# Attention values with V stationary, in a streaming encoder layer on one core

**Profiler page.** How to read it: one execution, slowest core, us unless ns; L and a number is a source line. 1 busy time by engine, 2 the same in 40 slices (tenths; PEclk the granted TensorE clock), 3 DMA queues, 4 the chain that set the end, 5 groups by cost and what they waited for, 6 DMA issues and landing times.

```text
span 1678.1 us, 23495 instructions
## 1 busy us (share of the span) xinstructions
PE 1610.6 (96%) x10124; PEld 1565.3 (93%) x10124; DVE 767.6 (46%) x984; ACT 283.0 (17%) x513; POOL 558.4 (33%) x282
## 2 busy tenths in 40 slices
PE   7999999999999999999999999999999999999993
PEld 7988888888999999999999999999999999999992
DVE  7655344443222116445534444344443444458556
ACT  5012222223200002122101001010010100113111
POOL 2331213122334434333433434334343343434330
PEclk9999999999999999999999999999999999999996
DMA  6300102000111114121111111111111111111102
GB/s 233 133 28 15 67 14 98 27 26 26 38 38 51 38 51 152 40 76 38 45 44 51 38 51 45 44 51 38 51 45 45 51 39 51 44 46 38 49 15 104
DMA packets 27880, 91.13 MB, mean 54 GB/s; under 512 B 4472, under 2 KB 4480, under 8 KB 27656
## 3 DMA queue, kind: packets, MB, share of 16 engines
q1 hardware_dynamic: 24904, 79.86, 15.3%
q10 hardware_dynamic: 2880, 9.84, 1.6%
HBM read 83.00 MB, written 9.83 MB: 55 GB/s over the span
## 4 chain that ended last, share of the span: by engine, by line
PE 91%; DVE 5%; issue 3%; DMA 1%; ACT 0%; SPq 0%; DVEq 0%
PE ps L515 71%; PE ps L527 4%; PE ps L529 4%; PE ps L528 4%; PE ps L661 3%; PE ps L643 2%; PE ps L620 2%; DVE pt_sb L1186 1%; DMA x_in<-xT 1%; DVE acc L1055 1%; DVE x_res L1418 1%; DVE h_lo L995 1%; DVE rms L1087 0%; DVE rms L1010 0%; PE ps L672 0%
## 5 line engine op out<-in xcount | busy, mean ns | idle before, releaser
L484 POOL TENSOR_TENSOR w_hi<-w_raw,zero 128x1024 fp32r<-128x1024 f32 x122 | 231.1, 1894 | 1057.4 <-PE ps L515 733.7
L515 PE MATMUL ps<-h_hi,w_hi 128*128 128x352 f32 x1536 | 332.8, 325 | 6.5 <-DVE gap L1009 2.9
L515 PE MATMUL ps<-h_hi,w_lo 128*128 128x352 f32 x1536 | 331.1, 323 | 0.0
L515 PE MATMUL ps<-h_lo,w_hi 128*128 128x352 f32 x1536 | 330.7, 323 | 0.0
L486 POOL TENSOR_TENSOR w_lo<-w_raw,w_hi 128x1024 fp32r<-128x1024 f32 x122 | 325.5, 2668 | 9.6
L515 PEld LDWEIGHTS ps<-h_hi,w_hi 128*128 128x128 f32 x1536 | 261.2, 189 | 9.4 <-issue 9.4
L515 PEld LDWEIGHTS ps<-h_hi,w_lo 128*128 128x128 f32 x1536 | 263.8, 188 | 0.0
L515 PEld LDWEIGHTS ps<-h_lo,w_hi 128*128 128x128 f32 x1536 | 260.8, 188 | 0.0
L1302 DVE TENSOR_TENSOR x_res<-ps,x_res 128x1056 f32<-128x1056 f32 x96 | 120.6, 1256 | 148.0 <-PE ps L515 148.0
L527 PE MATMUL ps<-h_hi,w_hi 128*128 128x352 f32 x480 | 160.0, 333 | 10.2 <-DVE w_lo L1037 8.8
L529 PE MATMUL ps<-h_hi,w_lo 128*128 128x352 f32 x480 | 154.7, 322 | 0.0
(11 more groups left out here) (170 smaller groups left out, 1777.5 us busy)
## 6 DMA issues: line engine op xcount, KB each, us to landing
w_raw<-w_stream SPq DMA_DIRECT2D x124, 512.0 KB, 3.6
x_in<-xT SPq DMA_DIRECT2D x8, 528.0 KB, 8.5
x_res<-xT ACTq DMA_DIRECT2D x8, 528.0 KB, 7.8
o_y<-x_res ACTq DMA_DIRECT2D x8, 528.0 KB, 2.9
bias_lines<-bias_line SPq DMA_DIRECT2D x1, 3072.0 KB
bias_sb<-bias_lines SPq DMA_DIRECT2D x4, 640.0 KB, 6.0
o_v<-vT SPq DMA_DIRECT2D x4, 272.0 KB, 2.1
o_k<-kT SPq DMA_DIRECT2D x4, 272.0 KB, 2.5
```

Source lines behind the costliest of these rows:

```text
L484: pool.tensor_tensor(w_hi[k][:], w_raw[k][:], zero[:].broadcast_to([P, KT * P]), ALU.add).then_inc(w_hi_done, 1)
L515: mm = pe.matmul(out[:, c, :], w, x[:, c * CW:(c + 1) * CW], start=first and n == 0, stop=last and n == 2)
```

**Old kernel.**

- median of 3 runs: 1678.16 us (1678.14 to 1678.4)
- the profiled execution: time, span: 1679.86 us, 1678.1 us
- TensorE busy, granted clock: 1610.6 us (96%), 0.99
- VectorE, ScalarE, GpSimd busy: 767.6, 283.0, 558.4 us
- chain that ended last: TensorE 91%, VectorE 5%, issue 3%, DMA 1%
- 105 to 412 us: TensorE, VectorE, ScalarE busy: 287.02, 130.67, 72.58 of 307 us

**Computes.**

```python
def band_attend(q, k, v, q_pos, k_pos, k_valid, rel_bias):
    s = jnp.einsum('bqhd,bkhd->bhqk', q, k).astype(jnp.float32) * (HEAD_DIM ** -0.5)
    rel = jnp.clip(q_pos[:, None] - k_pos[None, :], -REL_CLIP, REL_CLIP) + REL_CLIP
    s = s + rel_bias[:, rel].astype(jnp.float32)[None]
    s = jnp.where(k_valid[None, None, None, :], s, NEG_INF)
    p = jax.nn.softmax(s, axis=-1)
    return jnp.einsum('bhqk,bkhd->bqhd', p.astype(v.dtype), v)
# trunk_layer: z = rmsnorm(x) @ w_in -> u, q, k, v, gates
#   merged = g_pool * (pool_out @ w_pool_proj) + g_attn * (attn_out @ w_attn_proj)
#   x = x + merged @ w_out, then a gated FFN and a gated per-layer projection
```

**Patch.** The values take V (128 keys by 64 columns of one head) as the stationary operand and the transposed probabilities as the moving one, and write output transposed: head 0 to partitions 0 to 63, head 1 to 64 to 127. The transpose of the output and its tile are gone. ScalarE scales the probabilities by the inverse sums in place, ahead of their transposes, and copies the second group of transposes; VectorE copies the first and the third. The blocks of the two heads alternate in the groups. The first and third groups and V's transposes use bank 1, the second group bank 6, with counters by reader.

```diff
+TURN_BANKS = (1, 6, 1)
...
             def transposes(m, g):
-                pe.wait_ge(p_done, 2 * m + 1 + blocks[-1] // nb)
-                pe.wait_ge(turn_read, n - 1)
+                if g == 0:
+                    pe.wait_ge(p_scaled, 2 * m + 2)
...
+                    bank_ready(n)
                 for i, x in enumerate(blocks):
-                    h, b = x // nb, x % nb
+                    h, b = x % 2, x // 2
                     mm = pe.transpose(ps_turn(n)[:, i * P:(i + 1) * P], p_sb[h][:, b * P:(b + 1) * P], ident[:])
...
-            def values(m, h):
+            def values(m):
...
-                        mm = pe.matmul(ps_o[:, cols], pt, v_tok[j % 2][:, t + 1 - nb + b, cols], start=b == 0, stop=b == nb - 1)
+                    if b % 2 == 0:
+                        n = TURN["P", m, b // 2]
+                        pe.wait_ge(turn_read[n.reader], n.count)
+                    for h in range(2):
+                        cols = slice(h * HEAD, (h + 1) * HEAD)
+                        pt = pt_sb[:, (2 * b + h) * P:(2 * b + h + 1) * P]
+                        if t < QT:
+                            mm = pe.matmul(ps_o[cols, :], v_tok[j % 2][:, t + 1 - nb + b, cols], pt, start=b == 0, stop=b == nb - 1)
...
-            def turn_output(m):
-                n = TURN["O", m]
-                pe.wait_ge(o_read, m + 1)
-                pe.wait_ge(turn_read, n - 1)
-                pe.transpose(ps_turn(n)[:, 0:P], o_tok[:], ident[:]).then_inc(turn_done, 1)
...
-            def read_output(m):
...
-                for h in range(2):
-                    c = (2 * m + h) % 4
-                    ins = act.activation(o_tok[0:rows, h * HEAD:(h + 1) * HEAD], ps_o[0:rows, h * HEAD:(h + 1) * HEAD],
-                                         ACT.Copy, scale=rinv[0:rows, c:c + 1])
+            def scaled_p(m, h):
...
+                act.wait_ge(inv_done, n + 1)
+                act.activation(p_sb[h][0:rows, 0:nk], p_sb[h][0:rows, 0:nk], ACT.Copy, scale=rinv[0:rows, c:c + 1]
+                               ).then_inc(p_scaled, 1)
+
+            def copy_transposes(m):
+                if len(groups_of(m)) > 1:
...
+                    act.activation(pt_sb[:, blocks[0] * P:(blocks[-1] + 1) * P], ps_turn(n)[:, 0:len(blocks) * P], ACT.Copy
+                                   ).then_inc(turn_read[n.reader], 1)
...
-            for m in range(OUTS + 2):
-                if m >= 3:
-                    output_hi(m - 3)
-                if m >= 2:
-                    read_output(m - 2)
-                if m < OUTS:
-                    exponentials(m, 0)
-                    exponentials(m, 1)
+            for m in range(OUTS):
+                exponentials(m, 0)
+                exponentials(m, 1)
+                if m >= 1:
+                    output_hi(m - 1)
+                scaled_p(m, 0)
+                scaled_p(m, 1)
+                copy_transposes(m)
...
             for m in range(SLOTS):
-                if 3 <= m:
-                    output_lo(m - 3)
                 if 1 <= m <= OUTS:
                     invert_sum(m - 1, 0)
                     invert_sum(m - 1, 1)
+                if 2 <= m < OUTS + 2:
+                    output_lo(m - 2)
                 slot_chunk(FIRST_CHUNKS + m)
                 if 1 <= m <= OUTS:
-                    for g in range(len(groups_of(m - 1))):
+                    for g in range(0, len(groups_of(m - 1)), 2):
                         read_transposes(m - 1, g)
```

More of the change, by code:

```diff
@@ L173, in groups_of, with __init__, turn @@
     return [range(i, min(n, i + 4)) for i in range(0, n, 4)]
+class Turn:
+    def __init__(self, bank, reader, count, previous):
+        self.bank, self.reader, self.count, self.previous = bank, reader, count, previous
 def slot_turns():
-    turns = {("V", 0, a): a for a in range(VT_PARTS)}
-    n = VT_PARTS
+    turns, last, counts = {}, {}, {"dve": 0, "act": 0}
+    def turn(key, bank, reader):
+        counts[reader] += 1
+        turns[key] = Turn(bank, reader, counts[reader], last.get(bank))
+        last[bank] = turns[key]
+    for a in range(VT_PARTS):
+        turn(("V", 0, a), TURN_BANKS[a % 2], "dve")
     for m in range(SLOTS):
@@ L182, in slot_turns @@
             for g in range(len(groups_of(m - 1))):
-                turns["P", m - 1, g] = n
-                n += 1
+                turn(("P", m - 1, g), TURN_BANKS[g], "act" if g == 1 else "dve")
         if m % OTILES in VT_SLOTS and m // OTILES + 1 < PAIRS:
[L186 to L194, removed]
+            turn(("V", m // OTILES + 1, VT_SLOTS.index(m % OTILES)), TURN_BANKS[0], "dve")
+    return turns
+TURN = slot_turns()
 def build(nc, xT, pT, w_stream, w_group, relr, g_cols, bias_cols, pool_cols, dw_cols, ckT, cv, cpoolT, cconvT,
@@ L243, in build @@
         inv_cnt = fixed("inv_cnt", [PAIRS, PAD])
-        o_tok = fixed("o_tok", [P])
         u_tail = fixed("u_tail", [2 * PAIRS, HIST])
@@ L336, in ps_turn @@
         def ps_turn(n):
-            return bank(1 if n % 2 else 6)
+            return bank(n.bank)
         ps_o = bank(7, P)
@@ L374, in build @@
         chunk_read = sem("chunk_read")
-        turn_done = sem("turn_done")
-        turn_read = sem("turn_read")
+        turn_done = {"dve": sem("turn_done_dve"), "act": sem("turn_done_act")}
+        turn_read = {"dve": sem("turn_read_dve"), "act": sem("turn_read_act")}
+        p_scaled = sem("p_scaled")
         group_loaded = sem("group_loaded")
@@ L425, in load_pair @@
                     sp.wait_ge(s_read, 2 * OTILES * (j - 1))
-                    sp.wait_ge(pv_done, 2 * OTILES * (j - 1))
+                    sp.wait_ge(pv_done, OTILES * (j - 1))
                 sp.dma_start(ck_sb[j % 2][:], ckT[j]).then_inc(pair_loaded[j % 2], 16)
@@ L468, in _ @@
             sp.wait_ge(s_read, 2 * OTILES * (PAIRS - 1))
-            sp.wait_ge(pv_done, 2 * OTILES * (PAIRS - 1))
+            sp.wait_ge(pv_done, OTILES * (PAIRS - 1))
             sp.dma_start(wg_raw[:], w_group).then_inc(group_loaded, 16)
@@ L578, in _, with bank_ready @@
             first_norm(2)
+            def bank_ready(n):
+                if n.previous is not None:
+                    pe.wait_ge(turn_read[n.previous.reader], n.previous.count)
             def turn_value(j, a):
                 n = TURN["V", j, a]
-                if n >= 2:
-                    pe.wait_ge(turn_read, n - 1)
+                bank_ready(n)
                 for i in range(3):
@@ L588, in turn_value @@
                     mm = pe.transpose(ps_turn(n)[0:m, i * P:(i + 1) * P], vT[j % 2][:, b * P:b * P + m], ident[:])
-                mm.then_inc(turn_done, 1)
+                mm.then_inc(turn_done[n.reader], 1)
             for c in range(CH):
@@ L638, in transposes @@
                 blocks = groups_of(m)[g]
-                pe.wait_ge(p_done, 2 * m + 1 + blocks[-1] // nb)
-                pe.wait_ge(turn_read, n - 1)
+                if g == 0:
+                    pe.wait_ge(p_scaled, 2 * m + 2)
+                if n.bank == 0:
+                    pe.wait_ge(chunk_read, FIRST_CHUNKS + m + 2)
+                else:
+                    bank_ready(n)
                 for i, x in enumerate(blocks):
-                    h, b = x // nb, x % nb
+                    h, b = x % 2, x // 2
@@ L643, in transposes @@
                     mm = pe.transpose(ps_turn(n)[:, i * P:(i + 1) * P], p_sb[h][:, b * P:(b + 1) * P], ident[:])
-                mm.then_inc(turn_done, 1)
-            def values(m, h):
+                mm.then_inc(turn_done[n.reader], 1)
+            def values(m):
                 j, t = m // OTILES, m % OTILES
-                cols = slice(h * HEAD, (h + 1) * HEAD)
                 nb = blocks_of(t)
-                if t == 0 and h == 0:
-                    pe.wait_ge(turn_read, TURN["V", j, VT_PARTS - 1] + 1)
-                if h == 0 and m > 0:
+                if t == 0:
+                    v = TURN["V", j, VT_PARTS - 1]
+                    pe.wait_ge(turn_read[v.reader], v.count)
+                if m > 0:
@@ L666, in values @@
-                mm.then_inc(pv_done, 1)
-            def turn_output(m):
-                n = TURN["O", m]
-                pe.wait_ge(o_read, m + 1)
-                pe.wait_ge(turn_read, n - 1)
-                pe.transpose(ps_turn(n)[:, 0:P], o_tok[:], ident[:]).then_inc(turn_done, 1)
+                    if b % 2 == 0:
[6 more added lines that the diff above has]
+                            mm = pe.matmul(ps_o[cols, :], v_tok[j % 2][:, t + 1 - nb + b, cols], pt, start=b == 0, stop=b == nb - 1)
+                        elif b < PAST // P:
+                            mm = pe.matmul(ps_o[cols, 0:NEW], cv_sb[j % 2][:, b, cols], pt[:, 0:NEW], start=b == 0, stop=False)
+                        else:
+                            mm = pe.matmul(ps_o[cols, 0:NEW], v_tok[j % 2][0:NEW, QT, cols], pt[0:NEW, 0:NEW], start=False, stop=True)
@@ L678, in _ @@
                 pe.wait_ge(chunk_read, bank_free(d))
+                if 2 <= m <= OUTS + 1:
```

(71 more changed lines are left out.)

**Forecast.** The prediction took TensorE as the limit in the attention stage. From 1678 us it took 19 for the values and 7 for the output's transpose, giving 1652 us, range 1639 to 1669; faster 0.91, same 0.03, slower 0.06.

**Outcome.** The edit saved 1.4% of the run time.

| | before | after |
|---|---|---|
| median of 4 runs, on one chip | 1678.28 us (1678.14 to 1678.47) | 1654.31 us (1653.74 to 1654.91) |
| the profiled execution: time, span | 1679.86, 1678.1 us | 1653.74, 1651.7 us |
| TensorE busy, granted clock | 1610.6 us, 0.99 | 1585.6 us, 0.991 |
| VectorE, ScalarE busy | 767.6, 283.0 us | 756.6, 327.8 us |

The ratio is 0.9857 (95% interval 0.984 to 0.9874): 24.0 us less, with the clock unchanged.

A forecast was written before the change was run, and what follows sets the result against it.

The forecast's parts named there:

- TensorE sets the time in the attention stage: Attention stage: TensorE is the limit, busy 287 of the 307 us from 105 to 412 us; ScalarE has room.
- the column halves would overlap: Value matmuls: the two heads use different column halves and overlap, as row halves already do; saves 19 us.
- The value record: Value matmuls after the change: 75 ns a record, 1.5 us per full slot, about 34 ns less over 560 records.
- the loads of a 128-column stationary operand paced the old values: Old value matmuls: 117 ns a record from 128-column loads; the sample tile's, loading 32 columns, about 70 ns.
- The output's transpose: End of each attention slot: its removal saves about 0.2 us in each of 36 slots, 7 us.
- the waits would change little: Transposes and values: the third group still waits for VectorE's copy of the first; ScalarE takes one copy from VectorE.
- the scalings ahead of the transposes stay off the path: ScalarE before the transposes: scaled values stand near 380.1, next transposes start at 382.51; a 1 us shorter slot still fits.
- The way to a slower kernel: Value matmuls: no overlap, some 150 ns a record, costs 23 us, gives 7 back, 1694 us; slower had chance 0.06.
- The milder way: Value matmuls: column halves merely run one after another at 107 ns, about 1670 us; no chance of its own.

**Why the prediction came out right, with two terms that missed.**

The kernel went from 1678.3 to 1654.3 us; 1652 had been forecast, from 19 us saved in the values and 7 us with the output's transpose.

The main cause is that the value matmuls of the two heads, written to partitions 0 to 63 and 64 to 127, overlap in TensorE when they are neighbours. With the same matmuls issued one head after the other, the kernel took 1670.9 us: 16.6 of the 24.0 us hang on that alternation. Even in that order the heads overlap for about three records each where one ends and the other begins, so the overlap is worth more than 16.6 us. Twenty records take 2.18 us before, 1.95 with V stationary one head after the other, and 1.24 alternating, by the chain of waits:

```profile
365.80 2.18 PE ps L661 x20
```

(This line is of before.) The Trainium skill, in "TensorEngine Tiling (Array Packing)", section Performance Considerations, names this move: for a moving operand of 64 columns, swap the two operands and tile the columns in two. The trace agrees in direction: 109 ns a record became 62, a factor of 1.76.

Step by step:

- That TensorE sets the time in the attention stage held: the slot's whole gain of 0.94 us lies in TensorE's work behind the start of the values.
- That the column halves would overlap, argued from scores that overlap in row halves, held. The value record was mis-sized, 75 ns against 62 measured, because the row-half example holds only four records and a good part of its 0.39 us is the lone start and end: the chain of waits of before puts the same four at 0.22 us, 55 ns each. The term is about 22.5 us instead of 19, by the medians: the 24.0 less 1.5 for the output's transpose.
- That the loads of a 128-column stationary operand paced the old values fits the trace: their records start 112 ns apart, and the sample tile's, which load 32 columns and stream the same 64, 56. (The forecast had 117 and 70 ns, the first from a group's busy time and the second not from the line that it named, which gives 5.1 us for 64, or 80 ns.) But the shorter load by itself brought almost nothing: with 64 loaded and 128 streamed columns, records of one head start 110 ns apart. What is left after the alternation (16.6 us) and the output's transpose (1.5 us) is 5.9 us. For it the trace shows the overlap at the change of heads, with twenty records in 1.95 us against 2.18; no run took that overlap away too, so this last share is not shown.
- The output's transpose was mis-sized the other way: 7 us forecast, from the length of its record. One such transpose added to each of the 36 slots cost 1.5 us. A record's length is not what its removal returns where the next matmul starts under its tail; the distance between the starts around it is. The two misses, +3.5 and -5.5 us, nearly cancel, which is why the sum came within 2.3 us; that closeness is luck.
- That the waits would change little held: TensorE waits 17.3 us for copies of transposes, 19.1 before. With all copies given back to VectorE the kernel took 1653.5 us, so the split of the copies brought nothing: the third group of transposes waits for the first group's copy, which did not move.
- That the scalings ahead of the transposes stay off the path held: they end 1.9 us before the next transposes need them, though ScalarE is now busy 327.8 us instead of 283.0.
- The way to a slower kernel, loads and streams adding to 150 ns a record with no overlap, did not happen, and its price was misread: the 150 ns were four transposes in 0.60 us, the first one's lone start included, while inside a longer group transposes start 110 ns apart.
- The milder way, halves running one after another, had been put at 1670 us, and the run with one head after the other gave 1670.9. That agreement is luck: 1670 held 7 us for the output's transpose, which brought 1.5, and no overlap at all, of which that run keeps some.

**What to carry to other kernels.**

Where a matmul yields 64 columns per head, make the 64-column operand stationary, send the heads to different partition halves, and issue them in alternation: here the order alone was worth 16.6 us, on the same instructions, while the swap without any overlap would, by an estimate from the records' distances (110 ns against 112), have brought almost nothing. Price the removal of a TensorE instruction by the distance between the starts of its neighbours, not by its record. Moving a copy to another engine brought nothing here, as the wait ends with another copy.

**What the runs showed of the hardware.**

Five rows, each a run of like fp32 records; the distance between starts is the row's span less one record's length (0.27 us, 0.22 for the sample tile's), over the count less one. The first three are of before (values, transposes, the sample tile's values), the last two of the run with one head after the other:

```profile
375.20 1.95 PE L661 MATMUL ps<-v_tok,pt_sb 128*128 128x64 f32 x16
...
373.42 0.82 PE L643 MATMUL ps<-ident,p_sb 128*128 128x128 f32 x6
...
326.87 0.50 PE L663 MATMUL ps<-cv_sb,pt_sb 128*32 128x64 f32 x6
```

```profile
359.59 0.93 PE L680 MATMUL ps<-pt_sb,v_tok 128*64 128x128 f32 x7
...
320.84 0.51 PE L682 MATMUL ps<-pt_sb,cv_sb 128*64 128x32 f32 x6
```

With 128 columns loaded and 64 streamed it is 112 ns, with 128 and 128 110, with 32 and 64 56, with 64 and 128 110, and with 64 and 32 58. In these five the distance goes with the longer of the two operands (110 to 112 ns for 128 columns, 56 to 58 for 64), and the shorter one hardly shows.

In alternation the sample tile's sixteen take 0.59 us in the chain of waits, against 0.58 us for the eight of one head in the other order:

```profile
309.14 0.59 PE ps L682 x16
```

Two rows from inside such alternating runs of the changed kernel, the first of a full tile:

```profile
353.90 1.04 PE L680 MATMUL ps<-pt_sb,v_tok 128*64 128x128 f32 x15
...
309.16 0.57 PE L682 MATMUL ps<-pt_sb,cv_sb 128*64 128x32 f32 x13
```

That is 55 and 29 ns a record, half of 110 and 58: the two heads together take the time of one, also where a record streams only 32 columns. Over all twenty records of a full slot the mean is 62 ns, since their start and end take longer. In the slot shown, where TensorE goes from 128-column loads to 64-column ones and back, no weight load runs for 0.17 us, ahead of the values at 353.73 and behind them:

```profile
354.97 0.19 PEld L536 LDWEIGHTS ps<-h_hi,w_hi 128*128 128x128 f32 x1 [0.17 <-issue]
```

Before the change the loads at these two places followed without a pause. The prediction had no term for this; no run shows its cause or its price.

The loads overlap too: twenty of them span 1.07 us in alternation and 1.78 one head after the other. The Trainium skill, in "TensorEngine Tiling (Array Packing)", section Key Properties, says that different tiles can load weights and multiply in parallel; these two spans agree.
